# Moving the operand buffers that meet the weight units to another place modulo 256 bytes

**Profile.** One profiled execution on the slowest core, in us unless ns is written; L12 is line 12 of the kernel. 1 busy time (PEld: TensorE's weight loads), 2 busy tenths in 40 slices (PEclk: granted clock), 3 DMA queues, 4 the chain that ended last, 5 costly groups with the idle time before them and its releaser, 6 DMA issues. The chain is left out here.

```text
span 1816.1 us, 34904 instructions
## 1 busy us (share of the span) xinstructions
PE 1713.1 (94%) x12587; PEld 1612.1 (89%) x12587; DVE 1074.6 (59%) x2194; ACT 817.6 (45%) x1114; POOL 908.9 (50%) x267
## 2 busy tenths in 40 slices
PE   7889899999999999999988899699999999999996
PEld 7879889999998899999768799699999978888885
DVE  6857845434343554444886970945545277777775
ACT  4556443334647543344434544444444433333332
POOL 4544567788683378885213698966666600000000
PEclk9989999999998999999988999999999999999998
DMA  5432344555452245554102466545555687777784
GB/s 207 139 116 94 113 143 163 185 192 182 162 186 93 71 157 191 196 194 172 47 19 87 157 225 234 182 159 184 178 173 178 215 263 241 240 243 238 242 241 140
DMA packets 77436, 310.78 MB, mean 171 GB/s; under 512 B 8752, under 2 KB 10288, under 8 KB 60720
## 3 DMA queue, kind: packets, MB, share of 16 engines
q1 hardware_dynamic: 75008, 306.14, 50.5%
q10 hardware_dynamic: 2352, 3.59, 0.6%
HBM read 290.82 MB, written 18.87 MB: 171 GB/s over the span
## 5 line engine op out<-in xcount | busy, mean ns | idle before, releaser
L749 POOL TENSOR_TENSOR lo<-raw,hi 128x2048 fp32r<-128x2048 f32 x127 | 584.6, 4614 | 401.1 <-ACT hi L579 335.2
L357 PE MATMUL ps<-xc,hi 128*128 128x256 f32 x1912 | 544.5, 285 | 17.9 <-POOL lo L772 11.6
L358 PE MATMUL ps<-xcl,hi 128*128 128x256 f32 x1912 | 535.8, 280 | 0.0
L359 PE MATMUL ps<-xc,lo 128*128 128x256 f32 x1912 | 535.5, 280 | 0.0
L772 POOL TENSOR_TENSOR lo<-raw,hi 128x1024 fp32r<-128x1024 f32 x128 | 322.0, 2539 | 134.7 <-ACT hi L1736 134.7
L357 PEld LDWEIGHTS ps<-xc,hi 128*128 128x128 f32 x1912 | 364.1, 190 | 21.7 <-issue 10.2
L358 PEld LDWEIGHTS ps<-xcl,hi 128*128 128x128 f32 x1912 | 363.6, 190 | 0.1
L359 PEld LDWEIGHTS ps<-xc,lo 128*128 128x128 f32 x1912 | 362.8, 190 | 0.0
L1736 ACT ACTIVATE hi<-raw 128x1024 fp32r<-128x1024 f32 x256 | 264.8, 1057 | 211.4 <-PE ps L359 200.1
L2395 DVE TENSOR_TENSOR lo<-raw,hi 128x1024 fp32r<-128x1024 f32 x128 | 156.2, 1223 | 81.9 <-ACT hi L1736 81.9
L357 PE MATMUL ps<-hi,wgh 128*128 128x512 f32 x512 | 199.4, 389 | 1.5 <-DVE wgl L2406 1.5
(11 more groups left out here) (477 smaller groups left out, 3359.9 us busy)
## 6 DMA issues: line engine op xcount, KB each, us to landing
raw<-in_w_u SPq DMA_DIRECT2D x128, 512.0 KB, 4.3
raw<-in_w_v SPq DMA_DIRECT2D x128, 512.0 KB, 4.2
raw<-in_w_up SPq DMA_DIRECT2D x44, 1024.0 KB, 4.8
raw<-in_w_down SPq DMA_DIRECT2D x22, 1024.0 KB, 4.8
raw<-in_w_fox SPq DMA_DIRECT2D x16, 1024.0 KB, 4.9
act_save<-act_out SPq DMA_DIRECT2D x64, 256.0 KB, 2.1
act_in<-act_save SPq DMA_DIRECT2D x64, 256.0 KB, 3.2
raw<-in_w_xbc SPq DMA_DIRECT2D x12, 1024.0 KB, 5.0
```

The lines of the kernel that those rows point to most:

```text
L357: pe.matmul(o, ah, bh, start=start, stop=False)
L358: pe.matmul(o, ah, bl, start=False, stop=False)
L359: return pe.matmul(o, al, bh, start=False, stop=stop)
L749: return g.tensor_tensor(lo[slot][:], raw[slot][:], hi[slot][:].bitcast(F32), ALU.subtract)
```

**Starting point.**

| what | value |
|---|---|
| median of three runs | 1808.88 us |
| the profiled execution's own time | 1817.87 us |
| its span in the profile | 1816.1 us |
| mean granted TensorE clock | 0.971 |
| TensorE busy (matmuls) | 1713.1 us, 94% of the span |
| VectorE, ScalarE, GpSimd busy | 1074.6, 817.6, 908.9 us |
| HBM read | 290.82 MB, 171 GB/s over the span |

**Reference program.**

```python
def peer_ffn(xn, wq, keys, u_tab, v_tab):
    ...
    q = (xb @ wq).reshape(C, PEER_HEADS, 2, PEER_DK_HALF)
    s = jnp.einsum('chpd,hpnd->chpn', q, keys).astype(jnp.float32)
    sv, si = lax.top_k(s, K)
    ...
    u = u_tab[eidx]
    act = jax.nn.gelu(jnp.einsum('chkd,cd->chk', u, xb).astype(jnp.float32), approximate=False)
    w = (g * act).astype(xb.dtype)
    return jnp.einsum('chk,chkd->cd', w, v_tab[eidx])
```

**Change tried.** Three `to(64)` become `to(192)`, and the second pair of `wgh`/`wgl`, which lies in the dead `xh`, goes from 64 to 192 bytes behind its start. Then `xh`/`xl`/`xc`/`xcl`, `xn`/`oh`/`ol`/`tmp`/`ones`/`tri`/`cols` and all buffers of the phases (`hdh`, `hdl`, `xdh`, `xdl` among them) lie at 192 modulo 256 in place of 64. The units (`raw`, `hi`, `lo`), `h`, `acc`, `gates`, `oi`, `oj`, `wgh` and `wgl` stay at 128 modulo 256. No instruction, semaphore or transfer is added, removed or put elsewhere in the order.

```diff
@@ -159,7 +159,7 @@
     for s in range(2):
         lo.append(sb(f"lo{s}", [P, UNIT], F32R))
     rs = sb("rs", [P, 3, 32])
-    to(64)
+    to(192)
     xh_at = place["at"]
     xh = sb("xh", [P, KC, T2], F32R)
     xl_at = place["at"]
@@ -300,8 +300,8 @@
-    wgh = [sb(f"wgh{i}", [P, 2, SEQ], F32R, at=(hot_at + 4096, xh_at + 64)[i]) for i in range(2)]
-    wgl = [sb(f"wgl{i}", [P, 2, SEQ], F32R, at=(hot_at + 6144, xh_at + 64 + 2048)[i]) for i in range(2)]
+    wgh = [sb(f"wgh{i}", [P, 2, SEQ], F32R, at=(hot_at + 4096, xh_at + 192)[i]) for i in range(2)]
+    wgl = [sb(f"wgl{i}", [P, 2, SEQ], F32R, at=(hot_at + 6144, xh_at + 192 + 2048)[i]) for i in range(2)]
```

**Outcome.** The kernel now needs 0.78% more time.

The kernel with the change takes 1824.79 us (median of five runs, 1820.89 to 1826.87) against 1808.88 us (1807.88 to 1816.89): ratio 1.0078, 95% interval 1.0056 to 1.0100, so slower by 0.78%. The two traces are not at their medians: the one of before is of an execution of 1817.87 us, 9 us above its kernel's median, the one of after is of the shortest of the five, 1820.89 us. Their spans, 1816.1 and 1819.1 us, differ by 3.0 us only.

The account below looks back on a forecast made before the run. The prediction took TensorE's step in 8712 moved matmuls (985 to 1030 us) as the bound, with nothing added or removed and a likeliest sum of zero: 1807 us, 8 times in 10 between 1790 and 1828 us.

Parts of the forecast that it names:

- What bounds the kernel: Where the change acts, TensorE bounds: 8712 matmuls with a moved partner at 113 to 118 ns, 985 to 1030 us.
- What a nanosecond costs: Moved matmuls: each nanosecond of TensorE's step is worth 8.7 us, 0.48% of the time, all on the path.
- The step that failed: Products with v, partner at the unit's place, step 113.1 ns like moved matmuls; so place costs nothing, likeliest sum zero.
- The second argument: The same buffers' step differs by 5 ns between stretches without change of place, so something other than this offset sets it.
- The way named for a slower end: At 64 bytes behind, reads meet; the step rises 2 ns, 17 us, to about 1826 us; slower by over 0.5%: 0.22.

**Why the prediction was wrong.**

The main cause of the 0.78%: a matmul of 256 columns that multiplies a weight unit with its other operand, the partner, starts 113.35 ns (a short step) or 117.78 ns after the one before; a stretch that begins after a wait settles on one of the two and holds it as long as its partner keeps its place; and with the partners at 192 modulo 256, 64 bytes behind the units' 128, far fewer steps are short than with the partners at 64, in front of it. Three traces with all partners in front have 3505, 5515 and 3663 short steps (mean 4228), two with all of them behind 2461 and 1119 (mean 1790), out of some 8530. 2438 steps of 4.43 ns are 10.8 us, 0.60% of 1808.88 us; the full change measured again, beside twelve executions of the kernel before, cost 0.63% (interval 0.35 to 0.91). The executions of these five traces differ by less, 7.1 us on the mean, because the time outside these steps was some 4 us shorter in the two; so the near match of 0.60 and 0.63% is in part chance. Moving every address from xh on by 256 bytes, which leaves the places modulo 256, cost 0.09% (interval -0.12 to 0.31), moving the layer inputs xh and xc alone to 192 cost 0.58% (0.35 to 0.81), and moving all the other partners alone 0.19% (0.01 to 0.37). So it is the place modulo 256, and mostly that of the layer input.

- **What bounds the kernel: right.** TensorE's step is what matters; no instruction moved, and the idle time in front of the groups stayed.
- **What a nanosecond costs: right as far as the runs show.** The prediction put each nanosecond of the step at 8.7 us. The mean over both levels rose by 2438 x 4.43 / 8532 = 1.27 ns, and 1.27 x 8.7 = 11 us, beside the 0.63% (11 us) of the second measurement. Between two executions of the kernel before, 2010 short steps (8.9 us) went with 10.6 us.
- **The step that failed: that place doesn't set the step, and so a change of nearly zero.** The prediction compared the products with v, 113.1 ns for 256 columns with the partner at the units' own place, with a stretch of moved partners at 113.0 ns, and took two places of equal cost for evidence that place has none. 113.0 ns was a stretch that happened to hold the short level, the second FFN; the first FFN of that same trace held 117.5 ns at the same place. The price of a place lies in how often a stretch settles on the long level, and one stretch can't show that. Nor do the products with v stand for the others: in them the partner is the operand that TensorE loads and the unit streams past it (`ps<-hi,wgh`), and with the layer input in that role the same move worked the other way (below).
- **The second argument turned the wrong way.** That the same buffers ran at 113 and at 118 ns in different stretches was read as a step set by something else. It was the sign of two held levels, 4.43 ns apart, 39 us over the moved matmuls, and place acts on which one is held: with xc alone at 192, the change from a partner at 192 to one at 64, in a stream that ran on, flipped the step from 118 to 114 ns at every seam of both FFNs. (With the other partners alone at 192 it flipped in the first FFN and not in the second.)
- **The way named for a slower end was near.** It said that the step would rise by 2 ns of the 5 ns between stretches, to about 1826 us. It rose by 1.27 ns on the mean of the traces; that the time, 1824.79 us, came so close owes something to the base (next point). Hardly any step took a value in between: more stretches held the long one. This way was held for less likely than no change, on the two arguments above.
- **The base was low.** The 1808.88 us that all was reckoned from is the median of three executions. 58 later ones, in three groups on three chips, have medians of 1814.49, 1815.02 and 1810.70 us; those of the changed kernel are 1824.79 and 1824.00 us. Some of the first 0.78% may be the luck of three executions; the later 0.63% has less of it.

Where the loss sits, by the mean of the traces: the products with u lose 1354 short steps (6.0 us) and do so in every trace with their partner at 192 (70 at most of some 2890, against 979 at least with it at 64). Their input alone at 192 removed them, and put back to 64 alone restored them. The products with the input of the attention layer, where the partner is the loaded operand, go the other way and give back 609 (2.7 us). Both FFNs together lose 1215 (5.4 us), but this is in part a draw: the same program held the first FFN long in one execution and short in another, and with the change the second FFN short in one and long in another. The smaller products make up the remaining 477 (2.1 us).

What stays open: why a restart settles more often on the long level with xc at 192; how often an FFN falls on either level there, for which two traces are too few; and the split of the time, since moving the input of u alone cost 0.07% (-0.14 to 0.28) and moving all but it 0.19% (0.01 to 0.37), together less than the whole (the parts and the whole were measured on different chips). That a stretch takes over the state in which the one before ended would make the parts interact. For the halves behind a gate product the runs point to it: they alternate strictly, and which of the two is short differs between executions of one program, so a half's own addresses don't decide alone. For the long stretches it is argued, not shown. And no run moved the units: whether the partner's own place counts or its distance from the unit's is open.

**What to carry to other kernels.**

Where matmuls run back to back, take the time from start to start out of the trace, not the duration, and look at its distribution by stretch: two levels a few per cent apart can mean, as here, that where operands lie and how a stretch is entered cost time that no wait shows. Compare such layouts on many executions (here one program spread over 17 us in 23), and use a copy with all addresses moved and all places kept as the control. Try the place of one operand at a time: here the same move made one product slower and another faster.

**What the runs showed of the hardware.**

Not expected: matmuls of 256 columns in float32r held 113.35 or 117.78 ns for up to 1440 steps in a row, at granted clock 1.00 in both cases. The windows of the first FFN in the two traces of the kernel before, 1191 and 1238 matmuls in 140 us with TensorE busy throughout, differ in that at the same clock and nearly the same traffic (DMA share 0.53 and 0.55). Neither level is a level of the clock: the clock records of these traces hold half and full speed alone, and both windows have full speed, 1.00. (The Trainium skill, page "TensorE: Matmul & The Clock Gate", section "What's actually happening", has two states, 1.2 and 2.4 GHz; the traces agree.)

In the later products with u, TensorE runs eight matmuls of 128 columns and then 24 of 256, the half of a unit, 64 times over. With the partner at 64 modulo 256 exactly 32 of these 64 halves were short, in strict alternation, in all five traces with it there; with the partner at 192 none was, in all four. The products with v, 512 columns with a partner at the units' own place modulo 256, which no run changed, kept 226.7 ns throughout, twice the short step (884 or 885 matmuls in 200 us).
